# A cap of three on the gathered rows of each kind under way

### Which function is being tuned?

```python
def peer_ffn(hn, w_q, sub_keys_1, sub_keys_2, u_table, v_table):   # tables: 16384 x 1024 float32
    ...
    experts = e1 * N_KEYS + e2
    gates = jax.nn.softmax(best, axis=-1)
    def block(args):                       # 128 tokens
        xb, eb, gb = args
        u = u_table[eb]
        act = jax.nn.gelu(jnp.einsum('thkd,td->thk', u, xb).astype(jnp.float32)) * gb
        vv = v_table[eb]
        return jnp.einsum('thk,thkd->td', act.astype(vv.dtype), vv)
```

### Which lines change?

Ahead of the wait for its slot, a U row now also waits until the U row three before it has landed, and a V row until the V row three before it has. The wait of TensorE for a V row becomes a helper that both use. Rings, order of issue and transfers are as they were.

```diff
+UNDER_WAY = 3
...
+        def v_wait(engine, m):
+
+            slot = v_slot(m)
+            if slot < RV:
+                engine.wait_ge(v_landed[slot], 16 * v_filled(m))
+            else:
+                engine.wait_ge(u_landed[slot - RV], 16 * (u_filled(slot - RV) + v_filled(m)))
...
                     pool.wait_ge(idx_ready, b + 1)
+                if n >= UNDER_WAY:
+                    m = n - UNDER_WAY
+                    pool.wait_ge(u_landed[m % RU], 16 * (m // RU + 1))
                 if n >= RU:
                     pool.wait_ge(dotted, n - RU + 1)
...
                     pool.wait_ge(idxT_ready, b + 1)
+                if n >= UNDER_WAY:
+                    v_wait(pool, n - UNDER_WAY)
                 slot, times = v_slot(n), v_filled(n)
...
-                    slot = v_slot(m)
-                    if slot < RV:
-                        pe.wait_ge(v_landed[slot], 16 * v_filled(m))
-                    else:
-                        pe.wait_ge(u_landed[slot - RV], 16 * (u_filled(slot - RV) + v_filled(m)))
+                    v_wait(pe, m)
```

### Where does the old version spend its time?

One profiled execution on the slowest core, in us unless ns is written; L12 is line 12 of the kernel. 1 busy time (PEld: TensorE's weight loads), 2 busy tenths in 40 slices (PEclk: granted clock), 3 DMA queues, 4 the chain that ended last, 5 costly groups with the idle time before them and its releaser, 6 DMA issues.

```text
span 3623.8 us, 46325 instructions
## 1 busy us (share of the span) xinstructions
PE 2311.4 (64%) x16193; PEld 1412.7 (39%) x16193; DVE 2327.7 (64%) x5433; ACT 836.9 (23%) x2304; POOL 2292.0 (63%) x2091
## 2 busy tenths in 40 slices
PE   7673654747837738757848757758745775344466
PEld 6553444535514516534515425535432443000011
DVE  4437888857597587766697686757685668544400
ACT  3330102323113113313113213313211421111122
POOL 1002564667777777667677776657637767777775
PEclk9876677978858869978858868968776987555576
DMA  8633786999999999999999999999969999999999
GB/s 258 203 138 107 280 268 247 364 366 366 410 360 382 410 376 376 408 351 392 409 358 391 407 373 380 409 348 374 409 252 370 386 409 383 363 409 409 409 403 373
DMA packets 398904, 1276.24 MB, mean 352 GB/s; under 512 B 44301, under 2 KB 99666, under 8 KB 389458
## 3 DMA queue, kind: packets, MB, share of 16 engines
q0 software_dynamic: 294912, 1073.87, 76.6%
q1 hardware_dynamic: 85330, 157.45, 12.0%
q10 hardware_dynamic: 18432, 41.95, 3.2%
HBM read 1232.18 MB, written 40.93 MB: 351 GB/s over the span
## 4 chain that ended last, share of the span: by engine, by line
POOL 23%; PE 21%; DMA 20%; DVE 20%; issue 9%; ACT 3%; DVEq 3%; ACTq 1%; SPq 0%; POOLq 0%
PE zz L1408 12%; DMA v_ring<-in_peer_v,idxT 12%; POOL v_ring L655 11%; POOL u_ring L640 10%; DVE u_ring L998 6%; PE rr L1408 4%; PE va L1408 3%; DMA u_ring<-in_peer_u,idx 3%; DMA u_ring<-in_peer_v,idxT 2%; PE ox L1408 1%; DVE work L1322 1%; DVE work L1324 1%; DMA work<-d_gate 1%; DVE work L1034 1%; DMA work<-in_x 1%
## 5 line engine op out<-in xcount | busy, mean ns | idle before, releaser
L640 POOL DMA_INDIRECT u_ring<-in_peer_u,idx x1024 | 1161.3, 1134 | 852.6 <-DVE work L1338 391.2
L998 DVE SCALAR_TENSOR_TENSOR u_ring<-u_ring,hn_t 128x1024 f32<-128x1024 f32 x1024 | 1222.6, 1222 | 392.8 <-DMA u_ring<-in_peer_u,idx 389.5
L655 POOL DMA_INDIRECT v_ring<-in_peer_v,idxT x960 | 1060.7, 1105 | 435.3 <-issue 251.2
L1408 PE MATMUL va<-v_ring,column 128*32 128x256 f32 x7680 | 735.3, 487 | 640.0 <-DMA v_ring<-in_peer_v,idxT 605.5
L1408 PE MATMUL zz<-work 128*128 128x256 f32 (+3 forms) x3264 | 731.3, 384 | 51.2 <-DVE work L1175 11.6
L1408 PEld LDWEIGHTS zz<-work 128*128 128x128 f32 (+1 forms) x3264 | 548.7, 207 | 254.3 <-issue 134.6
L1408 PEld LDWEIGHTS va<-v_ring,column 128*32 128x32 f32 x7680 | 196.5, 123 | 1111.2 <-DMA v_ring<-in_peer_v,idxT 927.6
L721 ACT ACTIVATE column<-onehot,wT 128x32 f32<-128x32 f32 x1024 | 284.0, 314 | 834.8 <-PE va L1408 788.0
L1412 PE MATMUL zz<-ident,work 128*128 128x128 f32 x40 | 11.3, 427 | 219.8 <-DVE work L1338 183.6
L1408 PE MATMUL zz<-work,w_q_t 128*128 128x128 f32 x1024 | 131.5, 292 | 1.7 <-DVE work L1240 1.7
L1408 PEld LDWEIGHTS zz<-work,w_q_t 128*128 128x128 f32 x1024 | 126.6, 206 | 14.4 <-issue 12.3
(11 more groups left out here) (246 smaller groups left out, 2495.5 us busy)
## 6 DMA issues: line engine op xcount, KB each, us to landing
work<-d_w SPq DMA_DIRECT2D x42, 1024.0 KB, 9.0
work<-in_w_out ACTq DMA_DIRECT2D x64, 512.0 KB, 9.7
u_ring<-in_peer_u,idx POOLq DMA_INDIRECT x1024
v_ring<-in_peer_v,idxT POOLq DMA_INDIRECT x960
work<-d_kT SPq DMA_DIRECT2D x36, 256.0 KB
work<-d_v SPq DMA_DIRECT2D x36, 256.0 KB, 6.2
work<-in_x SPq DMA_DIRECT2D x16, 512.0 KB, 7.7
work<-in_w_in SPq DMA_DIRECT2D x8, 1024.0 KB, 6.3
```

The lines of the kernel that those rows point to most:

```text
L640: g.indirect_dma_start(u_ring[:, n % RU, :], None, u_rows, bass.IndirectOffsetOnAxis(idx[b % 2][:, s:s + 1], 0)).then_inc(u_landed[n % RU] ...
L655: g.indirect_dma_start(v_row(n), None, v_rows, bass.IndirectOffsetOnAxis(idxT[b % 3][:, t:t + 1], 0)).then_inc(v_landed[slot] if slot < RV ...
L998: v.scalar_tensor_tensor(u_ring[:, m % RU, :], u_ring[:, m % RU, :], 1.0, hn_t[b % 2][:, :], ALU.mult, ALU.mult, accum_out=dots[:, s:s + 1 ...
L1408: return t_.matmul(out_, lhsT, rhs, start=start, stop=stop, skip_group_check=True)
```

### How long did it take before?

| | before |
|---|---|
| time, median of three runs | 3623.02 us |
| the profiled execution's own time | 3625.54 us |
| its span | 3623.8 us |
| busy: TensorE, VectorE, ScalarE, GpSimd | 64%, 64%, 23%, 63% |
| moved by the DMA engines | 1276.24 MB, 352 GB/s over the span |
| of that by the gathers' queue (q0) | 1073.87 MB, 76.6% of the DMA engines' time |
| issues of U rows, of V rows | 1024, 960 + 64 |
| mean of one issue on GpSimd (U, V) | 1134, 1105 ns |

### What happened to the run time?

Run time went up by 3.5%.

With the cap the kernel takes 3751.33 us (median), against 3622.35 us before: a ratio of 1.0354, 95% interval 1.0334 to 1.0373, 129 us slower. The forecast of 3695 us had the direction; the time lies 6 us above its range.

The account below looks back on a forecast made before the run. The prediction took the DMA engines to bound the kernel from 667 to 3428 us and to be full in the tail. Its terms, 60 + 15 + 10 = 85 us, somewhat shaded, gave 3695 us, range 3640 to 3745.

Parts of the forecast that it names:

- The tail was forecast at 54 to 75 us: From 3428 us on, V rows alone, three under way: 1.65 to 1.8 us a row against 1.25, over 136 rows; 60 taken.
- shaded it to 1.65: Tail: about 1.65 us a row instead of 1.8, if some of the 5.4 us from issue to landing was other traffic.
- The alternating part was forecast at 15 us: From 667 to 3428 us, U and V alternating: 15 us for stalls that the shallower queue no longer covers.
- six rows of 1.25 us, 7.5 us, against a single 5.4 us: Alternating part: six rows under way are 7.5 us of work, more than 5.4 us to landing, so engines mostly stay fed.
- a shorter latency in the tail: Tail: the 85 us sum was somewhat shaded for this, giving 3695 us.
- rows which land early still fill the rings: Alternating part, six rows under way: said beside the claim that the DMA engines should mostly stay fed; no size of its own.
- U rows alone at the start were forecast at 10 us: From 339 to 667 us, 2.4 us a row, paced by VectorE: bursts may cost 10 us.
- The strongest way to the other side: Weights and keys land sooner, waiting stages run ahead, tail latency under 3.8 us, nothing lost there: about 3600 us; faster 0.06.

### Why was the prediction right in direction and too small?

- **The main cause.** The cap empties the queue of gathers. In the tail, where V rows go alone, a row was issued only when the one three before it had landed: 5.02 us on average from an issue to its last packet and 0.71 us until the next issue starts, over three rows, is the 1.91 us a row that was measured, against 1.25 before. Over 137 rows that is 90 us; 12 came back because the last row was issued 12 us before the end instead of 24, so the tail lost 77 us in the trace, and a kernel that had the cap in the tail alone was 81 us slower than before. The other 41 to 51 us fell in the part where U and V rows alternate: 41 in the trace, and a kernel with the cap everywhere but in the tail was 51 us slower.

- **The tail was forecast at 54 to 75 us, and 60 was taken; it cost 77.** The mechanism was right and the term too small. The prediction divided 5.4 us from issue to use by three, 1.8 us a row, and then shaded it to 1.65 because other traffic might be in the 5.4. The way to the last packet is indeed shorter in the tail, 4.93 us (median). But the way back, from there to the next issue (0.61 us), was left out, and it took what the shading gave, and more: the pace was 1.91 us a row. That the unshaded 75 us come within 2 us of the 77 is luck, for two errors cancel: the pace alone makes 90 us, and the 12 us that came back at the end were not in the prediction. The page "DMA: Bandwidth & Descriptors" of the Trainium skill (section "Anatomy of one DMA — SWDGE (gpsimd) path") fits 2.0 us plus bytes over 436e3 for a DMA, by our estimate 3.2 us for 512 KB; the tail here shows 4.0 us from the end of the issue to the last packet (4.93 less 0.94), with mostly two other rows on the way, and the first U row of the kernel before, into an empty queue, 3.9 us (5.05 less 1.11), so the measurement stands.

- **The alternating part was forecast at 15 us and cost 41 in the trace.** The step that failed set six rows of 1.25 us, 7.5 us, against a single 5.4 us, measured when the queue was idle. The six were seldom under way at once (5% of the part's packets started with six): GpSimd issues in one order, so a row that waits also holds the next of the other kind, and at an issue 3.8 other rows were on the way on average, at most 5. Packets that started with at most three rows under way rose from 19526 to 29906, about 6% of those took over 0.3 us against a median of 0.16, and the excess of such long packets grew by 41 us, the part's loss. And under load with the cap, the median from issue to last packet was 5.9 us, but a tenth of the rows needed 9.0 us and more, which 7.5 us of work do not cover. Before, up to 14 rows were under way at an issue. With four rows of each kind allowed, this part lost 3 us, so the six rows were just too few.

- **The sum was shaded once more.** The terms, 60 for the tail, 15 for the alternating part and 10 for the start, make 85 us; 13 of them were taken off for a shorter latency in the tail, which the 1.65 us a row had already counted. 129 us were measured.

- **That rows which land early still fill the rings, as the prediction had it, did not help.** The rings hold finished rows for the engines that use them; what feeds the DMA engines is the rows not landed yet, and in the alternating part that number fell from 6.1 to 3.8 at an issue.

- **U rows alone at the start were forecast at 10 us and cost 3.7 us in the trace.** From the first U issue to the first V issue it took 331.2 us against 327.5, but a kernel with no cap on its U rows took 331.1 us there too, so this is no more than kernels without that cap differ by. That stretch goes at 2.4 us a row, slower than the 1.91 us at which three rows under way went in the tail.

- **The strongest way to the other side did not come.** It held that weights would land sooner, the stages would run ahead, and the latency in the tail would be under 3.8 us. The loads of weights landed in 8.7 us instead of 9.0 (medians of the page), the stretch behind them grew all the same, and the latency in the tail was 4.93 us.

- **The waits themselves cost nothing that was seen.** With the same waits but eight rows allowed, the kernel took 3628.97 us against 3624.12, a ratio of 1.0013, whose interval reaches from 0.9998 to 1.0028.

What stays open: a cap on U rows alone cost the alternating part all of its loss (54 us in all, with the tail untouched), one on V rows alone about half (102 us in all, most of it the tail's), though either left 3.8 to 3.9 rows under way at an issue on average. The queue ran low less often with V alone (24719 packets started with at most three rows under way, against 30300), and why is not shown.

### What carries over to other kernels?

Count the way from issue to landing and back to the next issue, take a late row and not the mean one, and keep more work under way than the transfers get through in that time. Check how many rows really are under way when one engine issues two streams in turn, and check the stretches in which a single stream is left, for there a cap per stream leaves half of the depth. A ring's slots are not its depth in flight: a wait for an older landing cuts the one and leaves the other as it was. Raising the cap from three to four gave back nearly all of the alternating part but under 60% of the tail's loss (34 us of 77 stayed).

### What did the runs show that was not expected?

The busy share of the DMA engines understates a queue that runs short: 0.98 against 0.99 with 376 against 382 GB/s, and in the tail 0.85 against 1.03, 17% less, with 283 GB/s against 406, 30% less. A 4 KB packet takes 0.16 us as the median in both, and what the share hides sits in a few long ones (in the alternating part 1.8% of the packets, against 1.1% before), so the bytes moved are the better gauge.

TensorE's granted clock in the tail fell from 0.73 to 0.50, its lower level of 1.2 GHz, when it had longer to wait between rows; a row's product then takes 1.08 us instead of 0.64. That this does not set the pace is seen in the kernel before, which has such products in its tail too (1.08 us, from 3475 to 3482 us) and still takes its rows 1.28 us apart:

```profile
3475.91 1.08 PE L1408 MATMUL va<-v_ring,column 128*32 128x256 f32 x8 [0.19 <-DMA v_ring<-in_peer_v,idxT]
...
3477.19 1.08 PE L1408 MATMUL va<-v_ring,column 128*32 128x256 f32 x8 [0.20 <-DMA v_ring<-in_peer_v,idxT]
```

With four rows of each kind allowed the clock was 0.53, nearly as low, and the rows came 1.59 us apart.
